# Two layers of attention, eight cores: working buffers in four halves, the last z projection and the first output blocks woven into the last attention, the epilogue reordered

## The diff under test

The four regions of 16416 columns become separate buffers. A layer's transposed input takes two, its two sets of q, k, v, z the others. The output weights are loaded by column quarters: quarters 0 and 1 into the set of unit 6, quarters 2 and 3 into the first half of the input, after the z projection of its 1024 tokens. `rest` holds the last 20 quanta of unit 7's projection and then quarters 0 and 1 of output blocks 0 and 1 (16 quanta); it is woven into the attention of unit 7, which takes its blocks in ascending order with two score banks. The other units weave two quanta per tile at first, then evenly. In the epilogue the sum of squares is taken by quarters into a scratch of its own, the residual is loaded two blocks ahead, loads and stores move to GpSimd's queue, and the last block of layer 1 is normalised and stored by quarters. The diff, cut:

```diff
-        R = {"A": sb("A", [128, 2 * SETW], BF16), "B": sb("B", [128, 2 * SETW], BF16)}
+        H = [sb("H%d" % i, [128, SETW], BF16) for i in range(4)]
         W = [sb("W%d" % i, [128, KC, 256], BF16) for i in range(3)]
         L = sb("L", [128, 7168], BF16)
-        M = sb("M", [128, 7168], BF16)
+        M = sb("M", [128, 8192], BF16)
...
+        def half_slice(hs, kc, t0, t1):
+            off = ((t0 % 1024) // 512) * 8192 + kc * 512 + t0 % 512
+            return H[hs[t0 // 1024]][:, off:off + t1 - t0]
+        def half_view(hs, k0, k1, t0, t1):
+            off = ((t0 % 1024) // 512) * 8192
+            return H[hs[t0 // 1024]][:, off:off + 8192].rearrange("p (k t) -> p k t", k=KC)[:, k0:k1, t0 % 512:t0 % 512 + t1 - t0]
+        def rX(hs, k0, k1, t0, t1):
+            off = ((t0 % 1024) // 512) * 8192 + t0 % 512
+            return [("H%d" % hs[t0 // 1024], (off + kc * 512) * 2, (off + kc * 512 + t1 - t0) * 2) for kc in range(k0, k1)]
...
+        def wslot(n):
+            return n % 3 if n < 32 else (2, 1, 0)[(n - 32) % 3]
...
-        def merge(ag, na, pg, npq, front):
+        def merge(ag, na, pg, due, events, total=None):
             done = 0
             for i in range(na):
                 next(ag)
-                want = min(npq, int(math.ceil((i + 1) * npq / (na * front))))
-                while done < want:
+                for fn in events.get(i, ()):
+                    fn()
+                while done < due(i + 1):
                     next(pg)
                     done += 1
-                if pg is not None and done == npq:
+                if done == total:
                     next(pg, None)
             for _ in ag:
                 pass
-            if pg is not None:
-                for _ in pg:
-                    pass
 
...
-        def make_layer(li, Xn, Rn, resid_src, resid_reg, out_dst, out_reg, make_next):
+        def make_layer(li, Xn, Sn, resid_src, resid_reg, out_dst, out_reg, make_next):
...
+            Wn, X1n = (Sn[0], Xn[0]), (Xn[1], Sn[1])
...
-            pbank = {"n": 0}
+            pbank = {"n": 0, "of": (0, 1, 2, 3)}
 
             def next_pbank():
                 pbank["n"] += 1
-                return 2 + pbank["n"] % 2
+                return pbank["of"][pbank["n"] % len(pbank["of"])]
 
...
-                        yield from proj_tm((n0 + 2 + isz) % 3, o, isz, bp)
+                        yield from proj_tm(wslot(n0 + 2 + isz), o, isz, bp)
+                        if u == 7 and isz and bp == 3:
+                            load_wo(2)
+                            load_wo(3)
                     after_tile(n0 + 2 + isz)
-                if u == 7:
-                    load_wo()
 
...
-            def attn_unit(u, order, nqk):
+            def attn_unit(u):
...
-                    return I, m, j, t % NPT, i0, 2 * I + 2 - i0, t % nqk
+                    return I, m, j, t % NPT, i0, 2 * I + 2 - i0, t % 2
...
-            def load_wo():
-                for q4 in range(4):
-                    P.dma("pool", "wo%d" % q4,
-                          lambda e, q4=q4: e.dma_start(out=Xbuf[:, 4 * q4:4 * q4 + 4, :], in_=wov[:, 4 * q4:4 * q4 + 4, :]),
-                          writes=rX(Xn, 4 * q4, 4 * q4 + 4, 0, S))
+            def load_wo(p4):
+                for k0 in (0, 8):
+                    P.dma("pool", "wo%d_%d" % (p4, k0),
+                          lambda e, k0=k0: e.dma_start(out=half_view(Wn, k0, k0 + 8, p4 * 512, (p4 + 1) * 512),
+                                                       in_=wov[:, k0:k0 + 8, p4 * 512:(p4 + 1) * 512]),
+                          writes=rX(Wn, k0, k0 + 8, p4 * 512, (p4 + 1) * 512))
+
+            def load_ln():
+                P.dma("pool", "lg", lambda e: e.dma_start(out=lng, in_=ln_g[li:li + 1, :].partition_broadcast(128)), writes=r_lng)
+
+            def load_lb():
+                P.dma("pool", "lb", lambda e: e.dma_start(out=lnb, in_=ln_b[li:li + 1, :].partition_broadcast(128)), writes=r_lnb)
 
             def units():
                 for _ in proj_unit(0):
                     pass
-                up, mixed = tuple(range(8)), (0, 7, 1, 6, 2, 5, 3, 4)
-                for u in range(8):
-                    if u < 7:
-                        front = 1.0 if u < 6 else (0.85 if fox else 0.6)
-                        merge(attn_unit(u, up, 2), 146, proj_unit(u + 1), NQ, front)
-                    else:
-                        merge(attn_unit(u, mixed, 4), 146, None, 0, 1.0)
-
-            gslot = (32 * (li + 1) + 2) % 3
+                pbank["of"] = (2, 3)
+
+                def due(front, total):
+                    return lambda i: min(total, 2 * min(i, front) + (total - 2 * front) * max(0, i - front) // (144 - front))
+                for u in range(6):
+                    merge(attn_unit(u), 146, proj_unit(u + 1), due(12, NQ), {}, NQ)
+                p7 = proj_unit(7)
+                merge(attn_unit(6), 146, p7, due(12, 108), {})
+
+                def rest():
+                    yield from p7
+                    for p4 in (0, 1):
+                        for b in (0, 1):
+                            yield from epi_y(b, p4)
+                events = {0: (load_ln, lambda: load_res(0), lambda: load_res(1)),
+                          14: (lambda: load_g(0), lambda: load_g(1), lambda: load_wo(0), lambda: load_wo(1)),
+                          100: (load_lb,)}
+                merge(attn_unit(7), 146, rest(), lambda i: min(20, i * 20 // 84) + max(0, min(16, (i - 86) * 16 // 56)), events)
+                pbank["of"] = (0, 1, 2, 3)
+
+            gslot = wslot(32 * li + 30)
             gb = [W[gslot][:, 8 * k:8 * k + 8, :].rearrange("p a c -> p (a c)").rearrange("p (k t) -> p k t", k=KC) for k in range(2)]
             r_gb = [rW(gslot, 8 * k, 8 * k + 8) for k in range(2)]
 
+            def load_g(b):
+                s = b % 2
+                P.dma("sp", "gb%d" % s, lambda e: e.dma_start_transpose(out=gb[s], in_=gd[b * 128:(b + 1) * 128, :]),
+                      reads=rS("gd", (b // 2) * 8, (b // 2) * 8 + 8), writes=r_gb[s])
+
+            def load_res(b):
+                s = b % 2
+                rd = [(resid_reg, b, b + 1)] if resid_reg else []
+                P.dma("pool", "xr%d" % s, lambda e: e.dma_start(out=xres[s], in_=resid_src[b * 128:(b + 1) * 128, :]),
+                      reads=rd, writes=r_xres[s])
+
+            def epi_y(b, p4):
+                s = b % 2
+                xr = xres[s]
+                so = s * 16
+                bk = next_pbank()
+                for k0 in range(0, KC, 4):
+                    def g(e, k0=k0):
+                        ins = None
+                        for kc in range(k0, k0 + 4):
+                            ins = e.matmul(pb[bk][:, :], lhsT=gb[s][:, kc, :], rhs=half_slice(Wn, kc, p4 * 512, (p4 + 1) * 512),
+                                           start=(kc == 0), stop=(kc == KC - 1))
+                        return ins
+                    P.op("pe", g, reads=r_gb[s] + rX(Wn, k0, k0 + 4, p4 * 512, (p4 + 1) * 512), writes=rPB(bk))
+                    if k0 + 4 < KC:
+                        yield
+                rr = rng("E", 4096 + s * 4096 + p4 * 1024, 4096 + s * 4096 + (p4 + 1) * 1024)
+                P.op("dve", lambda e: e.scalar_tensor_tensor(out=xr[:, p4 * 512:(p4 + 1) * 512], in0=xr[:, p4 * 512:(p4 + 1) * 512],
+                                                             scalar=float(ALPHA), in1=pb[bk][:, :], op0=ALU.mult, op1=ALU.add,
+                                                             accum_out=lnst[:, so + p4:so + p4 + 1]),
+                     reads=rr + rPB(bk), writes=rr + rS("lnst", so + p4, so + p4 + 1))
+                yield
+
+            def epi_sq(b, p4):
+                s = b % 2
+                so = s * 16 + 4 + p4
+                rr = rng("E", 4096 + s * 4096 + p4 * 1024, 4096 + s * 4096 + (p4 + 1) * 1024)
+                P.op("act", lambda e: e.activation(out=sqo, in_=xres[s][:, p4 * 512:(p4 + 1) * 512], func=AF.Square, accum_out=lnst[:, so:so + 1]),
+                     reads=rr, writes=r_sqo + rS("lnst", so, so + 1))
+
...
-                    P.op("act", lambda e: e.activation(out=xbf, in_=xr, func=AF.Square, accum_out=c(6)),
-                         reads=r_xres[s], writes=r_xbf + rc(6, 7))
...
+                             reads=rx(lo, hi) + rc(13, 14) + r_lnb, writes=rx(lo, hi))
+                        out_dmas.append(P.dma("sp" if last else "pool", "xo%d_%d" % (s, n),
+                                              lambda e, lo=lo, hi=hi: e.dma_start(out=out_dst[b * 128:(b + 1) * 128, lo:hi], in_=xr[:, lo:hi]),
...
+                        ly.x1t = P.dma("sp", "xt", lambda e: e.dma_start_transpose(out=half_view(X1n, 0, KC, b * 128, (b + 1) * 128), in_=xbf),
+                                       reads=r_xbf, writes=rX(X1n, 0, KC, b * 128, (b + 1) * 128))
...
+                    if b + 2 < NB:
+                        load_res(b + 2)
+
                 for b in range(NB):
```

(103 more changed lines are left out.)

60 lines of the change are left out of this document (15 added, 45 removed).

## The program it belongs to

```
layer 0:  q, k, v, z, f = split(x @ w_in);  16 heads of 128
          s = q k^T / sqrt(128) + c_t - c_s     (c: running sum of log-sigmoid(f + b_f)), causal
          o = softmax(s) v
layer 1:  q, k, v, z = split(x @ w_in);  8 heads with two q/k maps of 128 and values of 256
          s_m = q_m k_m^T / sqrt(128) + bias(distance), causal
          o = (softmax(s_0) - lam * softmax(s_1)) v;  RMSNorm over 256;  times (1 - lambda_init)
each:     x <- LayerNorm(sqrt(2) * x + (o * silu(z)) @ w_out)
```

## Where the time went without the edit

| what | value |
|---|---|
| median of 3 runs | 3161.7 us |
| the profiled execution: its own time, and span | 3164.43 us, 3162.8 us (slowest core, 7) |
| spans of the eight cores | 3137.4 to 3162.8 us |
| mean granted TensorE clock, core 7 | 0.970 |
| TensorE busy | 2941.7 us, 93% of the span |
| VectorE, ScalarE busy | 1175.5 us, 1170.1 us (37% each) |
| chain that ended last | TensorE 82%, DMA 5%, VectorE 5%, issue 3%, ScalarE 2% |

### Profiler output for the unedited kernel

How to read it: one execution, slowest core, us unless ns; L and a number is a source line. 1 busy time by engine, 2 the same in 40 slices (tenths; PEclk the granted TensorE clock), 3 DMA queues, 4 the chain that set the end, 5 groups by cost and what they waited for, 6 DMA issues and landing times.

```text
span 3162.8 us, 62102 instructions; the slowest of 8 cores (3137.4 to 3162.8 us)
## 1 busy us (share of the span) xinstructions
PE 2941.7 (93%) x21268; PEld 1964.1 (62%) x21268; DVE 1175.5 (37%) x3194; ACT 1170.1 (37%) x2720; POOL 115.9 (4%) x238
## 2 busy tenths in 40 slices
PE   5999999999999996989799999999999999975998
PEld 3758676776868573334375858585858676743443
DVE  0232322222232322345215353534343444354455
ACT  0144554545454456222203333333333333253111
POOL 1000000000000000000000000000000000010000
PEclk9999999999999998999899999999999999987999
DMA  9222221222121228677421111111111111061555
GB/s 149 41 37 45 38 35 35 36 44 40 33 36 33 38 38 145 164 197 215 113 41 36 31 36 33 36 33 36 33 29 33 28 33 35 19 116 42 167 188 173
DMA packets 171970, 212.83 MB, mean 67 GB/s; under 512 B 105200, under 2 KB 150032, under 8 KB 155152
## 3 DMA queue, kind: packets, MB, share of 16 engines
q0 software_dynamic: 22800, 92.38, 18.1%
q1 hardware_dynamic: 148864, 116.47, 12.9%
HBM read 224.13 MB, written 51.90 MB: 87 GB/s over the span
## 4 chain that ended last, share of the span: by engine, by line
PE 82%; DMA 5%; DVE 5%; issue 3%; ACT 2%; SPq 2%; POOL 0%; DVEq 0%; ACTq 0%; POOLq 0%
PE pb L463 28%; PE pb L441 26%; PE pb L632 11%; PE pb L760 9%; PE pb L597 8%; DMA B<-M 2%; DMA W<-w_in 1%; DVE pb L611 1%; SPq L798 1%; DVE E L791 1%; DMA W<-gd 1%; DVE E L789 1%; DMA escr<-M 1%; DVE M L670 1%; ACT M L623 1%
## 5 line engine op out<-in xcount | busy, mean ns | idle before, releaser
L619 ACT ACTIVATE M<-pb,L 128x256 bf16<-128x256 f32 (+1 forms) x1152 | 509.1, 461 | 485.7 <-PE pb L597 308.7
L623 ACT ACTIVATE M<-pb 128x256 bf16<-128x256 f32 (+1 forms) x1152 | 412.6, 372 | 742.2 <-PE pb L597 366.8
L441 PE MATMUL pb<-A,W 128*128 128x512 bf16 x2048 | 519.8, 382 | 22.8 <-DMA A<-x_t 22.8
L463 PE MATMUL pb<-W,A 128*128 128x256 bf16 x4096 | 524.8, 274 | 12.8 <-DMA W<-w_in 10.2
L441 PE MATMUL pb<-B,W 128*128 128x512 bf16 x2048 | 521.2, 384 | 16.0 <-ACT A L450 14.7
L463 PE MATMUL pb<-W,B 128*128 128x256 bf16 x4096 | 517.2, 273 | 0.0
L632 PE MATMUL pb<-A,M 128*128 128x257 bf16 x2176 | 428.5, 279 | 31.7 <-ACT M L623 30.8
L463 PEld LDWEIGHTS pb<-W,A 128*128 128x128 bf16 x4096 | 400.4, 98 | 57.7 <-issue 14.0
L463 PEld LDWEIGHTS pb<-W,B 128*128 128x128 bf16 x4096 | 399.5, 98 | 46.7
L597 PE MATMUL pb<-A 128*128 128x256 bf16 (+1 forms) x1152 | 313.0, 273 | 39.6 <-ACT M L623 35.7
L632 PE MATMUL pb<-B,M 128*128 128x129 bf16 x2176 | 309.8, 223 | 12.7 <-ACT M L619 10.0
(11 more groups left out here) (81 smaller groups left out, 1709.6 us busy)
## 6 DMA issues: line engine op xcount, KB each, us to landing
W<-w_in POOLq DMA_DIRECT2D x61, 1024.0 KB, 9.6
gd<-M SPq DMA_DIRECT2D x128, 128.0 KB, 2.2
E<-x SPq DMA_DIRECT2D x16, 1024.0 KB, 5.9
x1d<-E SPq DMA_DIRECT2D x16, 1024.0 KB, 4.7
E<-x1d SPq DMA_DIRECT2D x16, 1024.0 KB, 5.4
y<-E SPq DMA_DIRECT2D x16, 1024.0 KB, 4.1
A<-w_out POOLq DMA_DIRECT2D x4, 2048.0 KB, 36.1
B<-w_out POOLq DMA_DIRECT2D x4, 2048.0 KB, 36.8
```

The lines of the kernel that those rows point to most:

```text
L441: ins = e.matmul(pb[bk][:, :], lhsT=W[slot][:, kc, m * 128:(m + 1) * 128], rhs=Xbuf[:, kc, tc * 512:(tc + 1) * 512], start=(kc == 0), stop ...
L463: ins = e.matmul(pb[bk][:, bb * 256:(bb + 1) * 256], lhsT=Xbuf[:, kc, b * 128:(b + 1) * 128], rhs=W[slot][:, kc, :], start=(kc == 0), stop ...
L619: P.op("act", lambda e: e.activation(out=Pt[s][:, 0:w], in_=src, func=AF.Exp, bias=bsel[:, m, j, 2 * I:2 * I + 1], scale=SCALE), reads=rPB ...
L623: P.op("act", lambda e: e.activation(out=Pt[s][:, 0:w], in_=src, func=AF.Exp, scale=SCALE), reads=rPB(bank), writes=r_Pt(s, 0, w))
```

## Measured

The kernel now needs 3.1% less time.

The changed kernel takes 3060.2 us in the median of four runs (3055.1 to 3072.3), against 3161.6 for the kernel before: a ratio of 0.9688, 95% interval 0.965 to 0.9726, or 101 us less. Now and then cores of one die run at a lower clock, whatever the kernel; ratios here leave such runs out, so that a kernel's median can stand above what its ratio says.

What follows compares the result with a forecast made beforehand. TensorE sets the pace almost everywhere, with too little work in each layer's last attention. Terms 62 + 24 + 47 - 16 + 19 + 3 = 139 us, so 3162 - 139 = 3023 us, range 2985 to 3085.

Steps and rivals of the forecast that it cites:

- The weaving into the last attention: Unit 7 of each layer: 20 projection quanta (17 us) and 64 output matmuls (14 us) hidden there, 31 us saved per layer.
- the shorter unit 6: Unit 6 of each layer loses its unwoven tail: 18 us saved in layer 1, 6 us in layer 0.
- That charge: Last attention: 8 us per layer charged for two score banks instead of four and fillers ahead of attention.
- Layer 0's output matmuls: 64 output matmuls (14 us) moved into the last attention, part of the 31 us per layer to leave the path.
- The two waits: After each last attention, TensorE's waits for first transposed blocks (23.5 and 18.4 us) vanish: 42 us, perhaps 5 of low clock.
- The scratch: Layer 0's epilogue: Square's own scratch returns 12 us of TensorE stalls and half of the 14.7 us handoff wait.
- The strongest way to be slower: Output weights in shorter rows block TensorE's queue: 50 us lost per layer at half transfer rate, two banks 25 more; 3175 us.
- The 25 us per layer that it put on two banks: In the slower case, two score banks lose 25 us more per layer, beside 50 us for late output weights.
- The 137 us of attention without projection work in layer 1: Layer 1's last attention, from last projection matmul (about 2780 us) to attention's end (2917 us), with TensorE waiting for exponentials and finishing.

## Looking back

### Why the prediction was right, and which of its steps were not

The kernel became faster, 3060 us against 3023 forecast in a range of 2985 to 3085. The direction and the range held, the range in part by luck: 101 of the 139 us expected came, and largely from other terms than those that carried the sum. The work woven into the last attentions, with what hung on it the largest term, came to nothing (70 us net forecast); a term that was sized too small and two that the sum did not have gave some 50 us in its place.

**What made the kernel faster** are four things, none of which is the woven work. Squares in a scratch of their own: 43 us from the first output matmul of layer 0 to layer 1's first exponential (386.9 to 344.0 us; with the shared scratch put back alone 387.2, and the kernel 32 us slower). First loads of the epilogue issued within the last attention: TensorE's two waits ahead of the epilogues went from 22.6 and 19.1 us to 0.7 and 0.8. Two quanta of projection matmuls per attention tile at the head of each attention: 22.6 us in units 0 to 5 of layer 1 (with the old pace put back alone, units of 164 us instead of 160, and the kernel 32 us slower). And unit 6, which no longer hurries its projection and starts with the same two quanta per tile: with nothing woven into unit 7 it still took 143.8 and 159.7 us against 149.2 and 171.3, 17 us less. Against these stands layer 0's unit 7, which took 17.7 us longer than before even with nothing woven in.

**The weaving into the last attention** is the step that failed. The forecast took TensorE's idle time in each layer's last attention as room that would hide 31 us of matmuls per layer. With the shorter unit 6 this was to save 86 us in all, less 8 per layer for two score banks instead of four and for woven work ahead of score matmuls. That charge was mis-sized: the last attention went from 64.5 to 99.3 us in layer 0 and from 94.1 to 118.3 in layer 1, 35 and 24 us longer instead of 8 and 8. Unit 6 gave 21.4 and 26.5 us and layer 1's output blocks 11.1, so that the sum of unit 6, unit 7 and layer 1's output blocks is 702 us before and after. With the weaving undone alone, and four score banks as before, the kernel took 0.9649 of the time before, against 0.9688 with the weaving: no loss.

In layer 1 the attention took 95.9 us with four banks and nothing woven, 100.9 with two banks, 118.3 with two banks and the woven work. In layer 0 it took 63.4 us with four banks, nothing woven and the first loads put behind the attention, 82.2 with these loads early, 88.1 with two banks, 99.3 with the woven work. So the woven work itself cost the attention 17.4 and 11.2 us, and the two banks 5.0 and 5.9, the latter beside a shorter stall and a lower clock. At two banks the weaving still was worth 12 us over all stages that it touches, and going from four banks to two cost 12. Idle time had misled me: I took TensorE's gaps in that attention for room. They lie in a loop from score matmul to exponential to the next score matmul, in which TensorE waited 24.2 us for exponentials in layer 0, and what TensorE does in between can delay that loop. Weaving with four score banks was not tried, as all eight banks are in use.

**Layer 0's output matmuls did not even leave its stage.** Those of blocks 0 and 1, 14 of its 31 us, were to shorten the epilogue; it took 230.9 us, against 229.7 with all matmuls in it. It starts with 57 matmuls in 20 us at a clock of 0.83, against 90 at full clock: TensorE ran out of matmuls while VectorE waited 7.3 us for a small load of layer 1.

**The two waits** were forecast to vanish with 5 us of low clock, 47 us; 41.7 became 1.5, 40 us less. With the loads put behind the attention alone (nothing woven, four banks), 9.2 us are back in layer 0 and 23.6 in layer 1. What was not forecast is the price of the early loads in layer 0. With nothing woven, they held SyncE's queue for 9.6 and 25.7 us and the stores behind them; the attention took 82.2 us with them and 63.4 without. In the changed kernel no core waits for a store there, so that its 99.3 us cannot be laid to this stall. The Trainium skill's page DMA: Bandwidth & Descriptors, section Queues, rings and completion order, says that the queues of different engines share the same 16 DMA engines, which take turns between them. The trace is in line with it: issuing the two transposing loads on SyncE's queue took 9.6 and 25.7 us while output weights moved on GpSimd's (DMA share 0.95 over that attention), and a median of 2.8 us once the attention was over; the taking of turns itself no view shows.

**The scratch** was taken as 12 us of TensorE's stalls and half of a 14.7 us wait at the handoff to layer 1, 19 us; 43 was measured, so this term was sized too small. I had counted only TensorE's waits. The 102.9 us that ScalarE waited for the transposing transfers ran through the normalisation of every block, and with the shared scratch that chain of copy, transfer, square and LayerNorm sets the epilogue's end.

**The pace of units 0 to 5** had no term in the sum at all. The strongest way to be slower, weights in shorter rows arriving late, did not come about: the weights landed within the attention, and TensorE waited for none of them. The 25 us per layer that it put on two banks are five and six in the runs (its sum gives 3173 us, not 3175). The 137 us of attention without projection work in layer 1 are some 8 too many: TensorE's last attention matmul ended at 2909 us, and 2917 lies within the wait that was counted beside it. The sum does not use it.

### What to carry to other kernels

Idle time of an engine inside a dependent loop is not free room: what is woven in can delay the loop, so compare with the bare loop at the same number of tiles in flight and at the number that it had. Look for the short tiles in which TensorE idles and put filler there, not evenly; here that was worth 4 us in a unit of layer 1. A scratch that a slow transfer reads and the next block's first step writes is worth a buffer of its own (43 us over sixteen blocks here), and a wait that runs through every block should be priced along the whole chain, not by the engine that you watch.

### What the hardware showed that was not expected

In the profiled run of the changed kernel two cores, 4 and 5, reached the first exponential at 180 us, the other six at 160 to 162. The granted clock was 0.81 on both for over 80 us, in which TensorE of core 4 was busy throughout; core 7 had 1.00 in the same stretch. The first line is core 4, the second core 7:

```profile
80.00:100.00 20.00, 20.00 (x164) 12.29 (x163) 1.39 (x2) 1.19 (x2) 0.00 (x0) 0.81 0.00 1
...
80.00:100.00 20.00, 20.00 (x172) 11.97 (x170) 2.39 (x4) 1.20 (x2) 0.00 (x0) 1.00 0.01 2
```

No core of the other profiled runs shows it (1.00 in the same stretch), so it is not laid to the change. The 20 us of that late start are the difference between the 92 us that the run's slowest core gained and the 112 of the stages.
